# Rotary angles and sines behind the first convolved stage, a score moved into a linear tile, and lambda between VectorE's other operations

### What is the reference?

```python
def rotary(x, pos):
    d = x.shape[-1]
    half = d // 2
    inv_freq = jnp.exp(-math.log(ROPE_BASE) * jnp.arange(half, dtype=jnp.float32) * (2.0 / d))
    ang = pos.astype(jnp.float32)[..., None] * inv_freq
    if x.ndim == 4:
        ang = ang[:, :, None, :]
    cos, sin = jnp.cos(ang), jnp.sin(ang)
    xf = x.astype(jnp.float32)
    x1, x2 = xf[..., :half], xf[..., half:]
    return jnp.concatenate([x1 * cos - x2 * sin, x1 * sin + x2 * cos], axis=-1).astype(x.dtype)
```

### Which lines change?

1. Step 0 of the first attention: L1511 goes behind the products for lambda; these are made one at a time, one behind the second take and one behind the squares; lambda itself goes between normed(0) and normed(1), the take of the third tile behind low_(1), the flag last. ScalarE makes its exponential for lambda between factor_(0) and factor_(1).
2. Step 1: TensorE makes score(1) behind block 3 of lin_(1), instead of ahead of lin_(1).
3. The ten angle operations go from steps 1 to 4 to the end of VectorE's conv_ffn, behind the last gated_ and ahead of the residual; each waits for the one before. ScalarE makes the sines between conv_ffn(0) and residual_squares; the extra table load behind them is gone, since residual_squares has one.

```diff
--- before.py
+++ after.py
@@ -783,10 +783,10 @@
                     lin_(2, {6: lambda: sums(0)}); sums(1)
                 elif proj:
                     if s == 1:
-                        lin_(0); score(0)
+                        lin_(0); score(0); lin_(1, {3: lambda: score(1)})
                     else:
-                        score(0); lin_(0)
-                    score(1); out_sum(); lin_(1); score(2); sums(0); turn_(0); turn_(1); values_turned(); score(3)
+                        score(0); lin_(0); score(1); out_sum(); lin_(1)
+                    score(2); sums(0); turn_(0); turn_(1); values_turned(); score(3)
                     lin_(2, {4: lambda: sums(1), 6: lambda: (turn_(2), turn_(3))}); product()
                 elif attn:
                     score(0); early(0); out_sum(); score(1); early(1); score(2); early(2); values_turned(); score(3)
@@ -1374,6 +1374,8 @@
                     pair(i, 0)
                     pair(i, 1)
                 gated_(FC - 1)
+                if n == 0:
+                    angles_in_turns()
                 residual(f"ffn{n}_out", f"ple{n}", f"ple{n}", g_hi, g_lo, q.h_gained)
 
             def c_bias_rows():
@@ -1469,12 +1471,12 @@
                 did(ve.tensor_reduce(regular[:, 0:1], a_step_ok, AX.X, ALU.min))
                 did(ve.tensor_copy(regular_i[:, :], regular[:, 0:1]))
 
-            def lam_products():
-                ve.wait_ge(q.lam_in, 16)
-                for x in range(2):
-                    did(ve.tensor_tensor(a_lam[:, 4, :], a_lam[:, 2 * x, :], a_lam[:, 2 * x + 1, :], ALU.mult))
-                    did(ve.tensor_reduce(lamd[:, x:x + 1], a_lam[:, 4, :], AX.X, ALU.add))
-                ve.sem_inc(q.lam_dots, 1)
+            def lam_product(x):
+                wait(ve, q.lam_in, 16 - 16 * x)
+                did(ve.tensor_tensor(a_lam[:, 4, :], a_lam[:, 2 * x, :], a_lam[:, 2 * x + 1, :], ALU.mult))
+                did(ve.tensor_reduce(lamd[:, x:x + 1], a_lam[:, 4, :], AX.X, ALU.add))
+                if x:
+                    ve.sem_inc(q.lam_dots, 1)
 
             ang, k_ = cosb[:, :], lnr[:, :]
             turn_parts = (6.28125, 0.0019340515136718750, 2 * math.pi - 6.28125 - 0.0019340515136718750)
@@ -1484,21 +1486,30 @@
                                                        op1=ALU.add)
 
...
+            def angles_in_turns():
+                ve.wait_ge(q.setup_step, steps[0] + 1)
+                for part in angles:
+                    steps[0] += 1
+                    part().then_inc(q.setup_step, 1)
+                    ve.wait_ge(q.setup_step, steps[0] + 1)
+                ve.sem_inc(q.lam_dots, 1)
+
+            def lam_difference():
                 ve.wait_ge(q.lam_exps, 1)
                 did(ve.tensor_tensor(nlam, lame[:, 1:2], lame[:, 0:1], ALU.subtract))
                 did(ve.tensor_scalar(nlam, nlam, LAM_INIT, None, ALU.subtract))
                 did(ve.tensor_scalar(asub, v1("a_sub"), 1.0 - LAM_INIT, None, ALU.mult))
 
+            def bias_by_case():
                 in_a_row = ve.value_load(regular_i[0:1, 0:1])
                 with ve.If(in_a_row < 1):
                     bias_of_any_positions()
@@ -1508,7 +1519,6 @@
             ve.tensor_copy(ones_r[:, 0, :], ones)
             ve.tensor_copy(ones_r[:, 1, :], ones64)
             regularity()
-            did(ve.tensor_scalar(ang, posf, v1("inv_freq"), None, ALU.mult))
             ve.wait_ge(q.r_ready, 1)
 
             def a_step(s, par, proj, attn, tail):
@@ -1589,13 +1599,6 @@
                     if tail:
                         out_lows(0, a_o, a_o_hi, a_o_lo, {5: (0, 1), 6: (2,), 7: (3,), 8: (4, 5), 9: (6,)}.get(s, ()))
 
-                def angles_():
-                    if 1 <= s <= len(angles):
-                        for part in angles[s - 1]:
-                            did(part())
-                    if s == len(angles):
-                        ve.sem_inc(q.lam_dots, 1)
-
                 def output():
                     if attn:
                         ve.wait_ge(q.a_pv, s)
@@ -1604,12 +1607,13 @@
                         ve.tensor_copy(a_rawo, obank[:, :]).then_inc(q.a_otaken, 1)
 
                 if s == 0:
-                    take_(0); take_(1); square_split(0); square_split(1); lam_products(); normed(0); take_(2); normed(1)
-                    low_(0); low_(1); lam_and_bias()
+                    take_(0); take_(1); lam_product(0); square_split(0); square_split(1); lam_product(1)
+                    did(ve.tensor_scalar(ang, posf, v1("inv_freq"), None, ALU.mult))
+                    normed(0); lam_difference(); normed(1); low_(0); low_(1); take_(2); bias_by_case()
                 elif proj:
                     biased(0); square_split(2); take_(0); biased(1); weights_(0); square_split(0); weights_(1)
                     take_(1); biased(2); lows(); biased(3); square_split(1); weights_(2); weights_(3); out_normed()
-                    normed(0); normed(1); take_(2); low_(0); low_(1); output(); angles_()
+                    normed(0); normed(1); take_(2); low_(0); low_(1); output()
                 elif attn:
                     biased(0); square_split(2); early(0); biased(1); out_normed(); weights_(0); biased(2); early(1); weights_(1)
                     lows(); biased(3); early(2); weights_(2); weights_(3); early(3, 4, 5); output()
@@ -2163,6 +2167,11 @@
                     pair(i, 1)
                 silu(FC - 1)
 
+            def sines():
+                ac.wait_ge(q.lam_dots, 2)
+                ac.activation(sinb[:, :], sinb[:, :], ACT.Sin)
+                ac.activation(cosb[:, :], cosb[:, :], ACT.Sin)
+
             def attn1_rounded(c):
                 if c == 0:
                     ac.wait_ge(q.h_rounded, 4 * DC)
@@ -2298,10 +2307,10 @@
                             .then_inc(q.a_tcopied, 1)
 
                 if s == 0:
-                    squared(0); squared(1); factor_(0); factor_(1)
+                    squared(0); squared(1); factor_(0)
                     ac.wait_ge(q.lam_dots, 1)
                     ac.activation(lame, lamd, ACT.Exp).then_inc(q.lam_exps, 1)
-                    high_(0); high_(1); split(2)
+                    factor_(1); high_(0); high_(1); split(2)
                 elif proj:
                     split(0); out_squared(); exps(0); out_high(); squared(0); exps(1); split(1); out_factor()
                     copied(0); squared(1); exps(2); exps(3); copied(1); values_copied(); factor_(0); factor_(1); copied(2)
@@ -2311,11 +2320,6 @@
                     early(2); exps(3); copied(0); copied(1); early(3); copied(2); copied(3); early(4)
                 else:
                     early(5); out_high(); out_squared(); early(6); out_factor()
-                if s == 5:
-                    ac.wait_ge(q.lam_dots, 2)
-                    ac.activation(sinb[:, :], sinb[:, :], ACT.Sin)
-                    ac.activation(cosb[:, :], cosb[:, :], ACT.Sin)
-                    ac.preload_act_table_set("natural_log_exp_and_others")
 
             a_steps(ac, a_step)
             ac.wait_ge(q.a_onormed, AH)
@@ -2326,6 +2330,7 @@
             load_p(0)
             residual_squares("a_wo1", "ffn0")
             conv_ffn(0)
+            sines()
             residual_squares("ffn0_out", "ple0")
             ple(0, "attn1")
```

17 lines of the change are left out of this document (8 added, 9 removed).

### Where does the old version spend its time?

How to read it: one execution, slowest core, us unless ns; L and a number is a source line. 1 busy time by engine, 2 the same in 40 slices (tenths; PEclk the granted TensorE clock), 3 DMA queues, 4 the chain that set the end, 5 groups by cost and what they waited for, 6 DMA issues and landing times.

```text
span 2211.6 us, 25914 instructions
## 1 busy us (share of the span) xinstructions
PE 2176.2 (98%) x10008; PEld 1707.9 (77%) x10008; DVE 1261.1 (57%) x2190; ACT 949.3 (43%) x1561; POOL 803.6 (36%) x311
## 2 busy tenths in 40 slices
PE   8999999999999999999999999999998999999998
PEld 6777788888887767768888888887774688888887
DVE  6887665553267778773655562266958543333224
ACT  6677543333235666653334332233237532222224
POOL 1322444444444212114444444434330244444432
PEclk9999999999999999999999999999999999999999
DMA  8211333333222211112333332344310133333222
GB/s 283 67 58 50 106 96 97 101 101 104 93 95 82 71 34 46 36 39 94 95 97 96 95 110 92 99 131 152 115 58 11 39 96 98 101 96 104 93 99 86
DMA packets 58073, 199.96 MB, mean 90 GB/s; under 512 B 6656, under 2 KB 10256, under 8 KB 57952
## 3 DMA queue, kind: packets, MB, share of 16 engines
q1 hardware_dynamic: 57008, 196.21, 27.6%
q10 hardware_dynamic: 944, 2.11, 0.3%
HBM read 196.15 MB, written 7.38 MB: 92 GB/s over the span
## 4 chain that ended last, share of the span: by engine, by line
PE 90%; DVE 5%; ACT 2%; issue 1%; DMA 1%; POOL 0%; DVEq 0%; ACTq 0%; SPq 0%
PE lin L538 25%; PE lin L540 24%; PE lin L539 24%; PE obank L896 1%; PE scores L874 1%; PE turn L694 1%; PE scores L878 1%; PE stat L700 1%; PE scores L731 1%; PE obank L774 1%; PE lin L606 1%; PE scores L1097 1%; PE obank L957 1%; PE lin L608 1%; PE lin L607 1%
## 5 line engine op out<-in xcount | busy, mean ns | idle before, releaser
L2629 POOL TENSOR_TENSOR w_lo<-slots,w_hi 128x1024 fp32r<-128x1024 f32 (+4 forms) x305 | 800.7, 2627 | 1383.3 <-ACT w_hi L2075 1371.5
L2075 ACT ACTIVATE w_hi<-slots 128x1024 fp32r<-128x1024 f32 (+4 forms) x308 | 346.7, 1126 | 597.2 <-DMA slots<-in_w_ffn_in 283.4
L538 PE MATMUL lin<-g_hi,w_hi 128*128 128x512 f32 x1400 | 549.7, 393 | 0.2 <-POOL w_lo L2629 0.2
L540 PE MATMUL lin<-g_hi,w_lo 128*128 128x512 f32 x1400 | 545.0, 389 | 0.0
L539 PE MATMUL lin<-g_lo,w_hi 128*128 128x512 f32 x1400 | 544.9, 389 | 0.0
L538 PEld LDWEIGHTS lin<-g_hi,w_hi 128*128 128x128 f32 x1400 | 262.8, 188 | 60.2 <-issue 4.7
L540 PEld LDWEIGHTS lin<-g_hi,w_lo 128*128 128x128 f32 x1400 | 262.8, 188 | 55.3
L539 PEld LDWEIGHTS lin<-g_lo,w_hi 128*128 128x128 f32 x1400 | 262.9, 188 | 54.8 <-issue 1.4
L1282 DVE TENSOR_TENSOR h<-lin,h 128x512 f32<-128x512 f32 x72 | 49.7, 691 | 304.1 <-PE lin L540 296.1
L538 PE MATMUL lin<-f_hi,w_hi 128*128 128x512 f32 x528 | 205.4, 389 | 0.0
L539 PE MATMUL lin<-f_lo,w_hi 128*128 128x512 f32 x528 | 205.4, 389 | 0.0
(11 more groups left out here) (481 smaller groups left out, 3504.3 us busy)
## 6 DMA issues: line engine op xcount, KB each, us to landing
slots<-in_w_ffn_in SPq DMA_DIRECT2D x132, 512.0 KB, 3.5
slots<-in_w_ffn_out SPq DMA_DIRECT2D x48, 704.0 KB, 4.1
slots<-in_w_ple SPq DMA_DIRECT2D x24, 640.0 KB, 3.8
slots<-in_w_a_qkv SPq DMA_DIRECT2D x24, 512.0 KB, 3.5
slots<-in_w_c_in SPq DMA_DIRECT2D x21, 512.0 KB, 3.5
slots<-in_w_b_wo SPq DMA_DIRECT2D x16, 512.0 KB, 3.5
slots<-in_w_b_pair SPq DMA_DIRECT2D x8, 768.0 KB, 4.3
slots<-in_w_b_pair SPq DMA_DIRECT2D x8, 512.0 KB, 3.5
```

What stands on the lines that cost most here:

```text
L538: pe.matmul(bank[:, parity, :], hi, x_hi, start=k == 0, stop=False)
L540: mm = pe.matmul(bank[:, parity, :], lo, x_hi, start=False, stop=k == len(rhs) - 1)
L2075: ac.activation(w_hi[:, slot, at_], slots[:, slot, at_], ACT.Copy).then_inc(q.hi_made, 1)
L2629: po.tensor_tensor(w_lo[:, slot, at_], slots[:, slot, at_], w_hi[:, slot, at_].bitcast(F32), ALU.subtract).then_inc(q.weights_split, 1)
```

### How fast was the old version?

| | us |
|---|---|
| median of 3 runs | 2212.93 |
| lowest and highest | 2212.16, 2215.02 |
| the profiled execution, its own time | 2213.36 |
| its span, first to last instruction | 2211.6 |
| TensorE busy in it | 2176.2 |
| VectorE busy | 1261.1 |
| ScalarE busy | 949.3 |
| GpSimd busy | 803.6 |

### What was predicted before the run?

The prediction took TensorE's instruction stream plus some 35 us of holes to bound the kernel. Terms -1.1 - 0.6 - 1.6 + 8.1 + 2.7 = +7.5 us gave 2220.5 us, range 2215.5 to 2224.5.

### Faster or slower?

The kernel needs nearly the same time, 0.31% more.

| | before | after |
|---|---|---|
| median, us (7 runs each) | 2213.32 | 2219.87 |
| lowest to highest | 2212.16 to 2215.57 | 2216.55 to 2225.53 |
| the profiled execution, its own time | 2213.36 | 2218.97 |
| its span | 2211.6 | 2217.2 |
| first scores of step 1 begin | 36.44 | 35.70 |

The ratio is 1.0031, with an interval from 1.0021 to 1.004: slower, by about 7 us (0.3%). The rows of after are read in the order of the prediction. First the page (its span, and the busy line of TensorE), which answers to the earlier trace rows: TensorE is as busy as before, so the kernel got a hole and not more work.

The account below looks back on a forecast made before the run.

Parts of the forecast that it names:

- opening, wait for a_sq_lo: Step 0: VectorE's first take starts earlier with L1511 moved, ending TensorE's wait for the sum of squares; -1.1 us.
- step 1, score(1): First attention, step 1: score(1)'s wait for biased(0) goes, shape changes and a new wait at score(3) come; -0.6 us.
- steps 2 to 7: First attention: without angles and sines the longer steps lose their excess over the last step; -1.6 us.
- third tile of ffn0_out: First convolved stage: the tile waits for weights queued behind angles, sines and a table load; +8.1 us.
- clock behind it: After the third tile's stall TensorE's granted clock falls; +2.7 us, bounds 0 and 3.4.
- all behind that: Behind ffn0_out TensorE paces everything, so nothing gives the shift back; 0 us.
- rival E: Opening and attention: the gains are not had, for instance GpSimd meets other operations, the stall stays; 2222.7 us, 8%.
- Rival B: End of first convolved stage: VectorE's cast misses GpSimd, so all ends 3.0 us earlier; stall 5.1, 2217.4 us, 8%.
- Rival D: Third tile of ffn0_out: its weights come in time after all and only the gains stay; 2209.6 us, 5%.
- VectorE's own takes cost nothing: First two tiles of ffn0_out: VectorE's takes at 520.5 and 521.1 precede the third tile's start; no cost.
- The sine's table load: End of first convolved stage: the load is issued at 512.8 into ScalarE's idle time; 0 us, 1.28 if uncovered.
- Rival A: End of first convolved stage: the sine's table load stands behind the angles' wait; 1.28 us more, 2221.8 us, 7%.

Follow-up runs that it names:

- e2: Changed kernel with the sines and their wait behind the two high parts, VectorE's order unchanged; 2223.1 us, ratio 1.0043.
- e4: Changed kernel with the last angle operation, a clamp, repeated ten more times ahead of the signal; 2226.31 us, ratio 1.0061.
- e6: e3 with score(1) behind block 1 of the tile instead of block 3; 2208.83 us, ratio 0.9976.
- e7: e3 with score(1) ahead of lin_(1), as before the change; 2211.45 us, ratio 0.9989.
- e9: Kernel before with only the lambda products between VectorE's operations and L1511 behind the takes; 2212.47 us, ratio 0.9991.
- e10: Changed kernel with score(1) behind block 1 of the tile in place of block 3; 2220.32 us, ratio 1.003.
- e11: Changed kernel with the angles back in steps 1 to 4, the sines kept at the end of conv_ffn; 2213.5 us, ratio 0.9992.
- e13: e6 run again, beside e12; 2209.07 us, ratio 0.9981.
- e1: Changed kernel with angles back in steps 1 to 4 and sines in step 5, so the opening's edits alone; 2214.71 us, ratio 1.0001.
- e3: Changed kernel with angles two at a time behind residual chunks 0 to 4, sines behind the sixth square; 2214.29 us, ratio 1.0002.
- e12: e3 run again, beside e13; 2212.57 us, ratio 0.9999.
- e8: Changed kernel with lambda and score(1) as before, so only angles and sines moved; 2220.92 us, ratio 1.0031.

### Why was the prediction right, point by point?

Forecast 2220.5 us, measured 2219.87; slower, as given 0.87. The terms, against the profiled execution:

| term | predicted | measured | |
|---|---|---|---|
| opening, wait for a_sq_lo | -1.1 | -0.74 | first scores 36.44 to 35.70; 0.18 of it by the wait |
| step 1, score(1) | -0.6 | -0.96 | 20.86 to 19.90 |
| steps 2 to 7 | -1.6 | -1.36 | 154.26 to 152.90 between the first scores |
| third tile of ffn0_out | +8.1 | +7.48 | 516.57 due, 524.05 |
| clock behind it | +2.7 | +1.66 | 0.24 x 6.91 |
| all behind that | 0 | -0.5 | +6.1 at the stall, +5.6 at the end |
| sum | +7.5 | +5.6 | |

**The opening: the right sign by luck.** The step "TensorE's 1.1 us wait for a_sq_lo ends with it" failed: 0.92 us of it are left. The other 0.56 of the 0.74 us were there before the wait, since TensorE's last matmul ahead of it began at 26.70 in place of 27.26, in a stretch of work that the edit doesn't touch. VectorE was free early, as said, but r was not there. VectorE's and ScalarE's timelines of after:

```profile
25.28 1.29 DVE L1302 TENSOR_TENSOR arena<-lin,r 128x512 f32<-128x512 f32 x2 [0.73 <-ACT r L2134]
...
22.88 1.06 ACT L2079 ACTIVATE w_hi<-slots 128x1024 fp32r<-128x1024 f32 x1 [3.90 <-DMA slots<-in_w_a_qkv]
...
24.55 0.64 ACT L2134 ACTIVATE r<-lnr 128x512 f32<-128x512 f32 x1
```

r stands behind a high part that waited 3.90 us for a DMA of weights. I had asked what holds VectorE and not what holds ScalarE, once VectorE is early. The price was misread too: the 1.60 us of L1511 were not its own length. It started while GpSimd's first w_lo of before was running; in its new place (L1611 of after) it takes 0.49:

```profile
23.14 2.63 POOL L2629 TENSOR_TENSOR w_lo<-slots,w_hi 128x1024 fp32r<-128x1024 f32 x1 [22.64 <-ACT w_hi L2075]
...
29.46 0.49 DVE L1611 TENSOR_SCALAR cosb<-arena,vec 128x512 f32<-128x512 f32 x1
```

Moving it takes 0.5 us out of VectorE's way, and a meeting can still take place with the operation in front. In eight of the twelve profiles with the new order (e2, e4, e6, e7, e9, e10, e11, e13) L1470 or its neighbour then took 2.5 to 2.8 us, and TensorE waited 0.5 to 2.3 us for a_sq_lo; in the other four (after, e1, e3, e12) it waited 0 to 0.9. In e8, which has L1511 in its old place, it waited 0.18. The first scores came at 35.6 to 39.1 us in the twelve, in nine of them later than the 36.44 of before, so no gain of the opening shows in these profiles; with only two in the old order, a small one can't be excluded. The meeting hangs on when GpSimd starts; it starts behind ScalarE's high part, which waits for the weights' DMA, and what sets their arrival, no run here tells.

**score(1) in the tile: right in after, and not the whole story.** Its wait went, and score(3) got the new one, 0.30 us and not 0.6. Of the 0.96 us gained, the move alone gives 0.50 (e1, with the angles still in step 1, takes 20.36 us); the rest comes only when the angles leave too, which alone give 0.03 (e8, 20.83). What the prediction did not see is who else moves with it. It followed VectorE's chain in time and stopped at TensorE; it did not lay GpSimd's third w_lo beside that chain. weights_(1) came 0.8 us later (44.16 to 44.98), close to GpSimd's operation, and rival E ("GpSimd meets other operations") held this only as a general chance of 8%, without the place or the price: 2.0 us of waiting for turn_(1), and a clock of 0.50 to 0.68 behind it (e2, e4, e11).

**The steps: right.** The long steps fell by what the earlier trace rows gave as their excess over 25.44, less 0.03 to 0.06 us each: all of them, the last too, now take 25.47 to 25.50. e8, with only the angles moved, has the same steps.

**The stall: right in every link.** 0.6 us short: VectorE's last f_lo ended 5.32 us before the third tile was due, not 4.94, and from there to the tile it took 12.80 us in place of 13.02, mostly by the ten operations (5.64 us, 5.9 forecast). Rival B's counter-argument is what happened: the cast escaped GpSimd (0.43 us at 501.59), and the next two-input operation, the f_lo at 502.05, met it in the cast's place for 3.60 us. e8 and e10 repeat the stall (7.34, 7.40), e4 lengthens it by what is added, e11 and e3 remove it. Rival D named two ways to the faster outcome. The first holds: in e11, without the angles in front, the same sines ahead of the high parts just fit (522.8 against 523.06). The second, the high part made ahead of the sines, does not: that is e2, and it is as slow. "VectorE's own takes cost nothing" held only behind the longer chain.

**The sine's table load: the right cost for a wrong reason.** The prediction hid it in ScalarE's idle time at 512.8. It isn't there at all: between the silu at 508.71 and the sine at 516.89 stands no load, and ScalarE has two instructions fewer than before (1559, 1561 then). The silu's table serves the sine. Rival A, which put 1.28 us on the path, could not have come true. The switch that is left costs its load and no more, as the prediction took it against the page "ScalarE: Activation LUTs" of the Trainium skill, section "What ACT_TABLE_LOAD costs": 518.05 + 1.28 is 519.33, and the high part starts at 519.34.

**The clock: the right mechanism, a size with a spread.** After a stall of 7.3 to 7.4 us it cost 1.66 us in after, 2.4 in e10, 2.5 in e8 and 3.1 in e2 (0.31 of 9.90), and after the 12.3 us of e4 1.6 (0.16 of 10.05). In after the slow time was 6.8 us in all, and half of it had passed before work began again. The 2.7 us taken from the earlier trace rows lie inside this spread, and the length of the stall doesn't set the cost. Further on the mixer's hole, 3.60 us against 3.42, was followed by 0.37 x 4.04 = 1.5 us lost where before had 0.42 x 6.45 = 2.7, which is most of why the end of the span moved by less than the stall. Differences of this size between two profiled executions are no effect of the change.

**What was luck.** The profiled execution gave +5.6 against a sum of +7.5, the medians +6.6. No term was off by more than 1.1 us, and those that were off lay on both sides; the one for the opening has its size by chance. The meeting in step 0 and the hole of step 1, neither of them foreseen, were missed in this execution; with the hole (24.55 us for step 1 in e2 against 19.90) the sum of +7.5 would have stood against +10.3.

### What carries over to other kernels?

Before work is put behind the last operation of a stage, list what is queued behind its semaphore on every engine: here the feeder of the next weights stood behind two small sines, and moving the sines behind the high parts only uncovered VectorE's own take. Put such work where the bound engine has long tiles and the others wait for it, two operations at a time. When an order is changed so that an engine's chain ends later, lay the other user of the shared port beside it, and in more than one execution: GpSimd's third w_lo began 7.6 to 10.2 us behind the first scores in the seven profiles with block 3, so a distance of 0.66 us in one of them is none. A place two blocks earlier, with the angles spread, gave a faster kernel (0.9976 and 0.9981 of before) than the kernel before or the one after. And a long operation that lay beside GpSimd's is not dear by itself: what is won by moving it is its length without the meeting, here 0.49 us and not 1.60.

### What did the runs show of the hardware that was not expected?

- A VectorE operation on one column (128x1, two inputs) that starts while a GpSimd tensor_tensor runs lasts until that one ends, 2.13 to 2.16 us in place of 0.16 (e2, e4, e11); a tensor_scalar of 128x512 lasts 3.45 in place of 0.42 (e2). Over all fourteen profiles a stretched operation ends 0.0 to 0.56 us behind the GpSimd operation. Takes that read a PSUM bank are not stretched: the 79 L1354 of after that start beside a w_lo last 0.68 to 0.69 us. GpSimd itself is hardly slowed: two w_lo operations took 6.99 us beside VectorE's, 6.42 without. An operation that is already running when GpSimd starts is not stretched (e12: L1563 at 44.28, 0.62 us, GpSimd from 44.79).
- Sin follows Silu without a table load (after and e11), while the logarithm's table behind it takes one of 1.28 us.
- A hole of 2.0 us, with short transposes of 128 columns behind it, brought the clock to 0.50 over the next 3.69 us (e2). Holes of about this length have either outcome: behind the wait for a_sq_lo the clock was 0.54 after 2.00 us (e6, over 3.70 us) and 1.00 after 2.27 us (e10, over 3.68 us), and behind the mixer's hole 0.64 after 2.11 us (e3) and 1.00 after 2.54 us (e12), over 4.00 us each. The mixer's holes of 3.35 us and more were all followed by 0.50 to 0.64 (before, after, e1, e7, e9).
